# Chunk inverse of an RWKV-7 layer: the turn at each level taken from TensorE to VectorE and ScalarE

### Which function is being tuned?

```python
def step(S, inp):
    r_t, w_t, k_t, v_t, kk_t, a_t = inp
    sa = jnp.einsum('bhij,bhj->bhi', S, -kk_t)
    S = (S * w_t[:, :, None, :] + sa[..., None] * (kk_t * a_t)[:, :, None, :]
         + v_t[..., None] * k_t[:, :, None, :])
    return S, jnp.einsum('bhij,bhj->bhi', S, r_t)

S_fin, ys = lax.scan(step, S0.astype(f32), seqs)
```

### Which lines change?

The four turns on TensorE and the ScalarE copy of their result go. VectorE transposes `Tt` to `Tm` in one instruction, each 32x32 block where it stands, ahead of its masking of the level. Since `Tt` is block diagonal in blocks of at most 32, this gives every 64x64 block turned, but on the partitions of its own chunk parity; the blocks that `level_t` needs on the other half of the partitions (`j != cp`) are moved there by ScalarE, in two instructions of 64 partitions x 256 columns, into a new tile `Tx`. `level_t` takes half of its stationary operands from `Tm` and half from `Tx`. The wait for `s_AX` at level 0 moves from ahead of the turns to ahead of `level_t`.

```diff
+        Tx = cutA(BLK // 2 * C).rearrange("p (q t) -> p q t", q=BLK // 2)
...
             def inverse_turned(m, l):
                 act.wait_ge(s_Tt, NLEV * m + l + 1)
-                mark(A(Tm.rearrange("p (h b) t -> p h b t", h=2),
-                       bk[:, 2:4, 256:512].rearrange("p h (b t) -> p h b t", b=TT), ACT.Identity), s_Tme)
+                for j in range(2):
+                    x, r = slice(j * C, (j + 1) * C), slice((1 - j) * C, (2 - j) * C)
+                    mark(A(Tx[x], Tm[r].rearrange("p (q c) t -> p c q t", c=2)[:, j], ACT.Identity), s_Tme)
...
                     last = mm(bk[x, cp, c], Mab[r, 2 * q + j, :], Tt[r, 2 * q + j, :], start=True, stop=True)
                 last.then_inc(s_Z, 1)
+
+            def level_t(m, l):
                 if l == 0:
                     pe.wait_ge(s_AX, 2 * m + 2)
-                for q in range(BLK // 2):
-                    c0 = 256 + q % 2 * P
-                    last = tr(bk[:, 2 + q // 2, c0:c0 + P], Tt[:, 2 * q:2 * q + 2, :].rearrange("p b t -> p (b t)"), ident[:, :])
-                last.then_inc(s_Tt, 1)
-
-            def level_t(m, l):
                 pe.wait_ge(s_Ze, NLEV * m + l + 1)
-                pe.wait_ge(s_Tme, NLEV * m + l + 1)
+                pe.wait_ge(s_Tme, 2 * (NLEV * m + l + 1))
                 for q, j, cp, x, r, c in corners():
-                    last = mm(bk[r, 2 + j, c], Tm[x, 2 * q + cp, :], Zt[x, 2 * q + cp, :], start=True, stop=True)
+                    turned = Tm[x, 2 * q + j, :] if j == cp else Tx[x, q, :]
+                    last = mm(bk[r, 2 + j, c], turned, Zt[x, 2 * q + cp, :], start=True, stop=True)
                 last.then_inc(s_T, 1)
...
             def level_z(m, l):
+                dve.wait_ge(s_Te, (NLEV + 1) * m + l + 1)
+                mark(V.transpose(Tm.rearrange("p b t -> p (b t)"), Tt.rearrange("p b t -> p (b t)")), s_Tt)
                 dve.wait_ge(s_Z, NLEV * m + l + 1)
```

### What does the profiler show before the change?

How to read it: one execution, slowest core, us unless ns; L and a number is a source line. 1 busy time by engine, 2 the same in 40 slices (tenths; PEclk the granted TensorE clock), 3 DMA queues, 4 the chain that set the end, 5 groups by cost and what they waited for, 6 DMA issues and landing times.

```text
span 1064.6 us, 24231 instructions
## 1 busy us (share of the span) xinstructions
PE 996.8 (94%) x10667; PEld 721.0 (68%) x10667; DVE 494.4 (46%) x968; ACT 342.6 (32%) x692; POOL 88.2 (8%) x146
## 2 busy tenths in 40 slices
PE   3789999999999999999999799999899999999996
PEld 1467767777776777767655477887675777776576
DVE  3974354553635454363555534575103554543105
ACT  2232333224233322323320334423223444453102
POOL 0011010011101011010100110000010001000101
PEclk9899999999999999999999899999999999999988
DMA  8602040220404022040162644017332223424002
GB/s 352 263 2 80 2 163 2 83 82 2 163 2 149 16 83 82 2 163 2 52 276 81 264 175 158 2 39 289 113 121 60 79 100 125 174 100 160 1 0 81
DMA packets 20137, 110.35 MB, mean 104 GB/s; under 512 B 7224, under 2 KB 11968, under 8 KB 13888
## 3 DMA queue, kind: packets, MB, share of 16 engines
q1 hardware_dynamic: 14144, 85.18, 21.4%
q0 software_dynamic: 2304, 20.97, 5.4%
q10 hardware_dynamic: 3584, 2.65, 0.8%
HBM read 102.27 MB, written 5.19 MB: 101 GB/s over the span
## 4 chain that ended last, share of the span: by engine, by line
PE 85%; DVE 7%; ACT 3%; DMA 2%; issue 2%; SPq 0%; ACTq 0%; DVEq 0%
PE pj L1038 21%; PE pj L1507 7%; PE pj L1428 6%; PE pj L1593 3%; PE pj L1279 3%; PE pj L1658 3%; PE bk L1149 2%; PE bk L967 2%; PE bk L1645 2%; PE bk L1155 2%; PE bk L1573 2%; PE pj L1448 2%; PE bk L1162 2%; DVE XM L1908 2%; PE pj L1677 2%
## 5 line engine op out<-in xcount | busy, mean ns | idle before, releaser
L1038 PE MATMUL pj<-XM,ring 128*128 128x260 f32 x992 | 251.7, 394 | 3.3 <-DVE R L1956 2.0
L1038 PEld LDWEIGHTS pj<-XM,ring 128*128 128x128 f32 x992 | 177.5, 190 | 40.2 <-issue 11.8
L1507 PE MATMUL pj<-R,ring 128*128 128x256 f32 (+1 forms) x352 | 78.3, 384 | 0.0
L1507 PEld LDWEIGHTS pj<-R,ring 128*128 128x128 f32 x352 | 66.6, 190 | 10.9 <-issue 0.9
L2016 DVE TENSOR_TENSOR arena<-arena,bk 128x512 f32<-128x512 f32 x40 | 27.5, 688 | 76.0 <-PE bk L1162 76.0
L676 ACT ACTIVATE ring<-bk 128x512 f32<-128x512 f32 x40 | 23.9, 597 | 106.7 <-PE bk L1155 106.4
L2011 DVE TENSOR_TENSOR arena<-bk,arena 128x512 f32<-128x512 f32 x40 | 27.7, 692 | 43.0 <-PE bk L1149 43.0
L1989 DVE TENSOR_TENSOR ring<-bk,arena 128x512 f32<-128x512 f32 x32 | 22.1, 689 | 35.0 <-PE bk L1104 34.4
L1279 PE MATMUL pj<-R,ring 128*128 128x512 f32 x64 | 32.4, 618 | 1.2 <-DMA ring<-in_w_out 1.2
L908 ACT ACTIVATE arena<-bk,arena 128x128 f32<-128x128 f32 (+3 forms) x32 | 16.9, 528 | 51.6 <-DVE arena L2302 51.6
L1162 PEld LDWEIGHTS bk<-arena,ring 64*64 64x64 f32 x1280 | 22.3, 134 | 15.6 <-issue 15.6
(11 more groups left out here) (366 smaller groups left out, 1770.6 us busy)
## 6 DMA issues: line engine op xcount, KB each, us to landing
ring<-in_ada SPq DMA_DIRECT2D x10, 2048.0 KB, 8.9
ring<-in_w_in SPq DMA_DIRECT2D x8, 2048.0 KB, 7.3
XM<-in_ada SPq DMA_DIRECT2D x6, 2048.0 KB, 13.4
ring<-in_b_w_in SPq DMA_DIRECT2D x3, 2048.0 KB, 7.7
ring<-in_w_out SPq DMA_DIRECT2D x2, 2048.0 KB, 8.1
R<-in_xT SPq DMA_DIRECT2D x2, 1040.0 KB, 6.0
R<-in_xT SPq DMA_DIRECT2D x1, 2080.0 KB, 12.3
XM<-in_Sd SPq DMA_DIRECT2D x1, 2048.0 KB, 18.5
```

The lines of the kernel that those rows point to most:

```text
L1038: last = mm(out, w[:, e, k, :], XM[:, e, k, a * HALF:(a + 1) * HALF], start=(k == 0), stop=(k == KT - 1))
L1507: last = mm(pj[:, v // 2 % 2, v % 2, 0:c.stop - c.start], w[:, k, e * P:(e + 1) * P], H1[:, k, c], start=(k == 0), stop=(k == KT - 1))
```

### What were the times without the change?

| what | value |
|---|---|
| median of three runs | 1071.62 us (1068.67 to 1071.75) |
| profiled execution: first to last instruction (the only time shown for it) | 1064.6 us |
| TensorE matmul busy | 996.8 us, 94% |
| VectorE / ScalarE / GpSimd busy | 494.4 / 342.6 / 88.2 us |
| chain that ended last, on TensorE | 85% |
| one pair of heads | about 62.5 us, eight of them from about 100 to 594 us |
| turns on TensorE (L1155) | 160, in 40 groups of four |
| copies of the turns on ScalarE (L676) | 40, 23.9 us |

### Faster or slower?

Change in run time: -1.6%.

The changed kernel took 1052.92 us (median of 4 runs, 1050.28 to 1055.23) against 1070.77 us before (median of 4 runs, the three that the forecast started from and one more): a ratio of 0.9838, 95% interval [0.9819, 0.9858], or 15 to 19 us less. Forecast were 1056.0 us, in a range of 1052.0 to 1063.5, by a gain of 15.6 us. The span of the profiled execution went from 1064.6 to 1051.8 us.

What follows compares the result with a forecast made beforehand. TensorE's own instructions were taken to set the time (busy 61.71 of 62.5 us a pair). Seven pairs' 13.7 us and the last pair's 1.85 made 15.6; span 1049.0 plus 7.0 gave 1056.0 us, range 1052.0 to 1063.5.

Steps and rivals of the forecast that it cites:

- The price of the turns: On TensorE, removing a level's four turns gives 0.40 us at levels 0, 1, 2 and 4, 0.36 at level 3.
- rival 4: On TensorE, each of 160 turns costs its recorded 273 ns: 43.7 us would go, 1028 us; chance 0.01.
- The cover: VectorE's transposition and ScalarE's moves hide beside TensorE's projection, with 0.5 us to spare at level 0, 0.8 at level 1.
- hand-overs: Time from the end of one piece to the start of the piece waiting for it, taken as at most 0.17 us.
- Rival 3: VectorE's transposition does its four partition blocks in turn, 2.77 us: slower, 1092 us; decides from about 1.9 us; chance 0.04.
- Rival 1: Transposition and moves, at upper bounds 1.24 and 2 x 0.60 us, only partly hidden: 8.5 us gained, 1063 us; chance 0.10.
- the estimate of 1.24 us: VectorE's transposition of 512 columns, reckoned as four of the skill's 311 ns for 128x128 bf16; used as upper bound.
- The last pair: Five levels give 0.39 us each, less 0.1 for VectorE's wait for a transfer: 1.85 us.
- The sum: Seven pairs at 1.96 us give 13.7, the last pair 1.85: 15.6 us in all, span 1064.6 to 1049.0.
- the step from the span to the runs: The median of the runs was taken as 7.0 us above the profiled span, so 1049.0 became 1056.0 us.
- the working behind that end: If only half of the projection's 0.19 us came back as cost, a level gives 0.50 us, 40 levels 20: 1051.6 us.
- Rival 2: TensorE frees 15.6 us, but other waits of the pair, for ScalarE and VectorE, take it up: 1071.6 us; chance 0.06.

Runs made afterwards that it cites:

- after, again: The changed kernel measured once more with no edit: 1051.79 us (5 runs), ratio 0.9845 to the kernel before; the column shows its profile.

### Why was the prediction right?

**The price of the turns.** Right, to some hundredths. Products to next products are 4.27 us instead of 4.66 at levels 0 and 1 (0.39 each, 0.40 forecast); level 3, charged with 0.36, gave 0.35 (306.05 to 311.94 before and 300.95 to 306.49 after, 5.89 and 5.54 us), since `head_sums` now waits for L638 as the working had it. A pair without a stall gained 1.84 to 1.92 us, forecast 1.96. That the eight matmuls behind the turns would take 1.95 again was read from another place of the chain and came out, so the 0.59 of the turns was rightly not taken as the gain; nor was the 273 ns of one turn's record (rival 4: 43.7 us).

**The cover.** Right in kind and too cautious in size. The transposition took 0.711 us (0.69 taken), a move 0.415 us (0.365 taken). The hand-overs, set at 0.17 us at most, were 0.03 to 0.04 ahead of the transposition and the moves; the third, from the moves to `level_t`, took 0.14 where it could be seen, near what was set. So 1.0 us were to spare at level 1 where 0.8 were reckoned, and 0.6 at level 0 where it was 0.5. Rival 3 decides later than from 1.9 us: with three transpositions (2.20 us) `level_t` of level 1 starts 3.08 us behind the products, 0.11 later than the 2.97 of before, so by the prediction's own measure the point is about 2.1 us (an estimate from these rows), and for the whole kernel 2.2. Rival 1 (both new operations at their upper bounds) did not come, and the estimate of 1.24 us that was made from the Trainium skill ("VectorE: DVE Perf Modes", The three transpose paths) for four times 128 columns in bf16 is above the measured 0.711 us for 512 fp32 columns; the measurement decides.

**The last pair.** Its five levels, from the first products to L1191 (L1190 after), take 21.96 us (531.27 to 553.23) instead of 23.91 (541.43 to 565.34) in the chain: 1.95 less, with no loss at level 1. The 0.1 us charged for the transfer that VectorE waits for was not needed.

**The sum.** Three times that these profiles show, in us, and the stretches between them:

| | before | after | after, again |
|---|---|---|---|
| first products of the first pair (`level_z`) | 102.83 | 104.99 | 103.64 |
| first products of the last pair | 541.36 | 531.20 | 529.42 |
| end of the span | 1064.6 | 1051.8 | 1048.5 |
| seven pairs | 438.53 | 426.21 | 425.78 |
| last pair to end | 523.2 | 520.6 | 519.1 |

Seven pairs gave 12.3 and 12.8 us where 13.7 were forecast. A pair's levels gave 1.92 and not 1.96. The rest went mostly to two costs that the working put at nothing. One is a transfer of output weights ahead of the last pair, which is on the chain before and after (8.28 and 8.19 us instead of 7.94). The other is gaps in which TensorE waits for nothing that the chain shows. In the trace after two pairs have one each (pieces of its chain):

```profile
258.04 0.80 issue
...
319.21 0.78 issue
```

In the second profile of the changed kernel they lie in the same two pairs at the same place (0.80 and 0.48 us), and every other profile without the turns has them in these pairs too, so they are not chance. Before, the seven pairs had one, in the first:

```profile
136.66 0.54 issue
```

Ahead of each of these gaps one packet of 16 KB on the DMA queue of instructions (q8) starts 1.8 to 1.9 us before the gap and lands before it, and TensorE goes on 1.3 to 1.5 us after that. This speaks for a wait for TensorE's own instructions; no run tests it, nor why the gaps lie elsewhere in the changed kernel. So of what the turns gave, 0.7 to 1.0 us were given back here.

The stretch behind the seven pairs gave 2.6 and 4.2 us where 1.85 were forecast. There the profile of before had a gap of the same kind, and one group of four matmuls at the lower clock:

```profile
572.03 0.85 issue
...
587.78 1.99 PE bk L1257 x4
```

The same group after took

```profile
574.50 1.10 PE bk L1256 x4
```

since the granted clock was 0.50 there before and 1.00 after. Neither lies in the work that was changed. With like mean clocks the spans differ by 16.1 us, where the working had 15.6. That the sums are so near is in part luck: the seven pairs gave 0.9 us too little, the first phase of the changed kernel was 0.8 us longer, and the end gave 2.3 us more than forecast, 1.7 of them by the gap and the lower clock of the profile before.

**What was wrong** is the step from the span to the runs. The prediction put 7.0 us around the span, the distance of the runs' median from the profiled execution, as if it were fixed. But runs lie 1.8 to 1.9 us above their own spans (1053.58 for 1051.8, 1050.28 for 1048.5); the other 5 us are those by which that execution was faster than the median of three runs. So the forecast of 1056.0 us is that median, 1071.62, less 15.6, and the median of three was high: 23 runs of the kernel before have 1068.99 and nine more 1070.12, from which 15.6 would give 1053.4 and 1054.5. That is 1.5 to 2.6 of the 3 to 4 us by which the forecast was too high. The rest is the gain by medians (17.9 and 17.2 us), above that of the trace but with an interval (15 to 19 us in the result) that takes in 15.6; what it comes from isn't shown. That the first median lies in the range is a narrow thing: the second, 1051.79 us, lies just below its lower end of 1052.0, and the working behind that end gave 1051.6.

Rival 2 (given back elsewhere) came only in the 1 us of the gaps and the transfer: the waits that it named moved with TensorE, as argued.

### What carries over to other kernels?

Price an operation on the engine that sets the time by what the chain loses without it, not by its record: four turns with records of 273 ns each were worth 0.39 us together. Work moved to an idle engine is free up to a point that can be reckoned from the starts in the timeline and measured by doing it twice and three times; here two transpositions were just too many for the tightest level, and three used up the whole gain. When one engine sets the time, look next for the places where it stands still: one edit that frees a PSUM slot a ScalarE instruction earlier gave a quarter to a third of what the whole change gave.

### What did the runs show that was not expected?

- Ahead of the pairs TensorE's granted clock between 30 and 45 us was 0.54 in one execution and 0.81 in another of the same kernel, and spans of the same kernel went from 1047.5 (mean clock 0.981) to 1053.9 us (0.972). A gain of 1.5% needs several runs.
- A transposition of 128x512 fp32 in 32x32 blocks by VectorE takes 0.711 us in all 40 cases, hardly more than an elementwise product of two tiles of that size (0.69 us). ScalarE's move of 64x256 across the halves of the partitions takes 0.415 us out of SBUF, where the row of that shape out of PSUM showed 0.365.
